# Encoder trunk in fp32: adaLN jobs turned by TensorE and summed by VectorE, and in the down stages turned one unit earlier

**Profiler page.** One profiled execution on the slowest core, in us unless ns is written; L12 is line 12 of the kernel. 1 busy time (PEld: TensorE's weight loads), 2 busy tenths in 40 slices (PEclk: granted clock), 3 DMA queues, 4 the chain that ended last, 5 costly groups with the idle time before them and its releaser, 6 DMA issues.

```text
span 2398.5 us, 45405 instructions
## 1 busy us (share of the span) xinstructions
PE 2318.9 (97%) x18804; PEld 2219.7 (93%) x18804; DVE 1455.9 (61%) x2667; ACT 908.8 (38%) x1968; POOL 306.0 (13%) x369
## 2 busy tenths in 40 slices
PE   7999999999998999999999999998999999999998
PEld 4999999978887999999999999997888789999998
DVE  5477758666667756656566665656666675533223
ACT  4322233355566422222442222333655563222232
POOL 0000002321114300001220000123011161000001
PEclk8999999999999999999999999998999999999999
DMA  8356545422223144545514454541333222433331
GB/s 256 113 167 174 170 127 168 119 69 81 80 74 92 45 133 141 150 120 164 149 44 137 136 159 125 164 127 53 90 103 109 82 80 74 138 97 89 90 92 51
DMA packets 392700, 277.66 MB, mean 116 GB/s; under 512 B 11104, under 2 KB 349824, under 8 KB 392496
## 3 DMA queue, kind: packets, MB, share of 16 engines
q1 hardware_dynamic: 385792, 254.77, 36.4%
q0 software_dynamic: 6704, 19.99, 2.9%
HBM read 263.48 MB, written 12.81 MB: 115 GB/s over the span
## 4 chain that ended last, share of the span: by engine, by line
PE 87%; DVE 7%; ACT 2%; issue 2%; DMA 2%; POOL 0%; SPq 0%; ACTq 0%; DVEq 0%; POOLq 0%
PE lin L1035 64%; PE lin L1292 10%; PE lin L1055 2%; PE ps_s L1344 2%; PE ps_o L1425 2%; PE ps_t L1366 1%; DVE acc L2023 1%; PE ps_t L1315 1%; DMA raw<-in_ffn_w_down 1%; DVE x L2108 1%; PE ps_s L1111 1%; DVE h_lo L2135 1%; DVE neg_max L2458 1%; DVE sums L2070 1%; ACT w_hi L1539 1%
## 5 line engine op out<-in xcount | busy, mean ns | idle before, releaser
L1035 PE MATMUL lin<-h_hi,w_hi 128*128 128x272 f32 x2640 | 568.0, 290 | 3.0 <-ACT work L1619 2.1
L1035 PE MATMUL lin<-h_hi,w_lo 128*128 128x272 f32 x2640 | 565.1, 289 | 0.0
L1035 PE MATMUL lin<-h_lo,w_hi 128*128 128x272 f32 x2640 | 563.0, 288 | 0.0
L1984 DVE TENSOR_TENSOR w_lo<-raw,w_hi 128x1024 fp32r<-128x1024 f32 (+1 forms) x263 | 319.9, 1221 | 311.0 <-ACT w_hi L1539 309.5
L1035 PEld LDWEIGHTS lin<-h_hi,w_hi 128*128 128x128 f32 x2640 | 422.8, 189 | 5.1 <-ACT work L1619 2.8
L1035 PEld LDWEIGHTS lin<-h_lo,w_hi 128*128 128x128 f32 x2640 | 423.4, 189 | 0.0
L1035 PEld LDWEIGHTS lin<-h_hi,w_lo 128*128 128x128 f32 x2640 | 420.6, 189 | 0.0
L1539 ACT ACTIVATE w_hi<-raw 128x1024 fp32r<-128x1024 f32 (+1 forms) x263 | 270.0, 1036 | 181.2 <-DMA raw<-in_ffn_w_down 143.3
L2023 DVE SCALAR_TENSOR_TENSOR acc<-raw,silu_c,acc 128x512 f32<-128x512 f32 x448 | 313.7, 759 | 0.0
L1035 PE MATMUL lin<-act_hi,w_hi 128*128 128x272 f32 x1296 | 284.9, 290 | 5.9 <-DVE w_lo L1984 5.9
L1035 PE MATMUL lin<-act_hi,w_lo 128*128 128x272 f32 x1296 | 283.2, 290 | 0.0
(11 more groups left out here) (327 smaller groups left out, 3454.3 us busy)
## 6 DMA issues: line engine op xcount, KB each, us to landing
raw<-in_w_ada SPq DMA_DIRECT2D x128, 512.0 KB, 3.8
raw<-in_ffn_w_gate SPq DMA_DIRECT2D x88, 512.0 KB, 3.8
raw<-in_ffn_w_up SPq DMA_DIRECT2D x88, 512.0 KB, 3.8
raw<-in_ffn_w_down SPq DMA_DIRECT2D x64, 448.0 KB, 4.2
raw<-in_ffn_w_down SPq DMA_DIRECT2D x32, 512.0 KB, 4.8
raw<-in_w_in_ab SPq DMA_DIRECT2D x24, 512.0 KB, 3.9
raw<-in_w_in_c SPq DMA_DIRECT2D x24, 512.0 KB, 3.8
start_w<-in_w_ada SPq DMA_DIRECT2D x16, 512.0 KB, 12.0
```

Source lines behind the costliest of these rows:

```text
L1035: m = nc.tensor.matmul(out[a], w_tile(w, k), mv[:, k0 + k, half(a)], start=first and k == 0 and n == 0, stop=last and k == u["tiles"] - 1 ...
L1984: nc.vector.tensor_tensor(w_all(w_l, u["tiles"]), raw_all(u, w_l), w_all(w_h, u["tiles"]).bitcast(F32), ALU.subtract).then_inc(lo_done, 1)
```

**Starting point.**

- time, median of 3 runs: 2401.23 us (2400.63 to 2403.25)
- the profiled execution, own time: 2400.34 us
- its span in the profile: 2398.5 us
- PE busy: 2318.9 us (97%)
- DVE busy: 1455.9 us (61%)
- ACT busy: 908.8 us (38%)
- chain that ended last, PE's share: 87%
- PE waits for VectorE's split of the weights (`w_lo` L1984): 6.6 us, 8 times
- VectorE waits for the jobs' sums (L2020, `ps_o` and `ps_t` of L1097): 18.3 us, 9 times
- 300 to 385 us (down part of the first stage): PE, DVE, ACT busy: 84.32, 54.28, 27.08 of 85.00 us

**Reference program.**

```
mod = silu(c) @ w_ada + b_ada                  # c: (2, 1024), w_ada: (1024, 9216) in each layer
h = rmsnorm(x, g_pre) * (1 + mod[scale]) + mod[shift]
x = x + res_w * (1 + mod[gate]) * rmsnorm(out, g_post)
# out: swiglu (w_gate, w_up 1024 x 2816, w_down 2816 x 1024), attention mixer, swiglu
```

**Patch.** The four small matmuls become four transposes of the blocks of `acc` into a whole PSUM bank; VectorE adds the 64 values of each conditioning row with one reduction of 128x512 to 128x8 in `coefs`. In the down parts this step stands behind unit f + 3 and no longer behind unit f + 4; in the gate/up parts it stays where it was. `sel` and its three memsets go, and waits on the count of constants are renumbered.

```diff
-            def sum_job(n, j):
+            def turn_job(n, j):
                 pe.wait_ge(acc_folded, JOB_POS[n] + 1 - len(START))
                 pe.wait_ge(job_coef, JOB_POS[n] - 1)
                 pe.wait_ge(pre_done, 2 * KT * (j + 1))
-                out = job_cols(n)
+                out = job_bank(n)
                 for b in range(JB):
-                    m = nc.tensor.matmul(out[:, 2 * b:2 * b + 2], acc[:, 0, b * P:(b + 1) * P], sel[:],
-                                         start=True, stop=True)
+                    m = nc.tensor.transpose(out[:, b * P:(b + 1) * P], acc[:, 0, b * P:(b + 1) * P], ident[:])
                 m.then_inc(job_summed, 1)
...
             def project(j, kind):
-                sums_behind = {f + 4: n for f, n in DN_JOBS[j].items()} if kind == "ffn" else {}
+                sums_behind = {f + 3: n for f, n in DN_JOBS[j].items()} if kind == "ffn" else {}
...
             def coefs(n):
                 dve.wait_ge(job_summed, JOB_POS[n] + 1)
-                src = job_cols(n).rearrange("p (k g) -> p k g", g=2)
+                if JOB_POS[n] < len(START):
+                    src = start_cols(n).rearrange("p (k g) -> p k g", g=2)
+                else:
+                    src = job_sums[:]
+                    parts = job_bank(n)[:, :].rearrange("p (k g q) -> p k g q", k=JB, g=2)
+                    step(nc.vector.tensor_reduce(src, parts, AX.X, ALU.add))
```

More of the change, by code:

```diff
@@ L305, in program @@
         ident = sb("ident", [P, P])
-        sel = sb("sel", [P, 2])
         mean_w = sb("mean_w", [P, P])
@@ L318, in program @@
         co_tmp = sb("co_tmp", [P, JB, 2])
+        job_sums = sb("job_sums", [P, JB, 2])
         neg_max = sb("neg_max", [P, 10])
@@ L462, in start_rows, with start_cols, job_bank @@
             return start_w[:, JOB_U * i, 0, :]
-        def job_cols(n):
-            i = JOB_POS[n]
-            return (start_bank(i) if i < len(START) else (ps_o, ps_t)[i % 2])[:, 0:2 * JB]
+        def start_cols(n):
+            return start_bank(JOB_POS[n])[:, 0:2 * JB]
+        def job_bank(n):
+            return (ps_o, ps_t)[JOB_POS[n] % 2]
         def square_slot(i):
@@ L855, in _ @@
             nc.gpsimd.memset(zero[:], 0.0).then_inc(pool_const, 1)
-            nc.gpsimd.memset(sel[:], 0.0).then_inc(pool_const, 1)
             for h in range(4):
                 nc.gpsimd.memset(neg_slope[:, h:h + 1], -(2.0 ** (-8.0 * (h + 1) / 4))).then_inc(pool_const, 1)
-            pool.wait_ge(pool_const, 10)
+            pool.wait_ge(pool_const, 9)
             nc.gpsimd.affine_select(out=ident[:], in_=ident[:], compare_op=ALU.not_equal, fill=1.0, base=0,
@@ L863, in _ @@
                                     pattern=[[-1, P]], channel_multiplier=1).then_inc(pool_const, 1)
[L864 to L868, removed]
+            pool.wait_ge(pool_const, 11)
             pool.dma_start(lam_in[:].rearrange("p a d -> p (a d)"),
@@ L1083, in first_cols @@
                 pe.wait_ge(rows_out, i + 1)
-                out = job_cols(START[i])
+                out = start_cols(START[i])
                 for b in range(JB):
@@ L1201, in gate_up @@
                         if not up and f in sums_at:
-                            sum_job(sums_at[f], j)
+                            turn_job(sums_at[f], j)
             def project(j, kind):
                 base = ITEMS * ffn_index(j)
-                sums_behind = {f + 4: n for f, n in DN_JOBS[j].items()} if kind == "ffn" else {}
+                sums_behind = {f + 3: n for f, n in DN_JOBS[j].items()} if kind == "ffn" else {}
                 groups_of = out_order(kind, j)
@@ L1235, in project @@
                         if part == 0 and i in sums_behind:
-                            sum_job(sums_behind[i], j)
+                            turn_job(sums_behind[i], j)
                         if part == 2 and i == 0:
                             mean(j, 0)
-            pe.wait_ge(pool_const, 14)
+            pe.wait_ge(pool_const, 11)
             pe.wait_ge(const_in, 16 * 6)
@@ L1784, in _ @@
             nc.scalar.activation(silu_first[:, 0:2], ps_s[:, 0, 0:16:KT], ACT.Silu).then_inc(silu_c_done, 1)
-            act.wait_ge(pool_const, 10)
+            act.wait_ge(pool_const, 9)
             for m in range(KT):
@@ L2347, in _ @@
             nc.vector.tensor_copy(ada_b[:].rearrange("p l f -> p (l f)"), ps_s[:, 1, 0:144]).then_inc(vec_const, 1)
-            dve.wait_ge(pool_const, 14)
+            dve.wait_ge(pool_const, 11)
             nc.vector.tensor_reduce(sel4[:], ident[:].rearrange("p (g c) -> p c g", c=32)[:, 0:2, :], AX.X, ALU.add)\
@@ L2407, in first_stage @@
                     dve.wait_ge(rel_loaded, 16 * 8)
-                    dve.wait_ge(pool_const, 15)
+                    dve.wait_ge(pool_const, 12)
                     step(nc.vector.memset(rel_bias[0:HD, :, 2 * P - HD:2 * P], NEG))
```

**Outcome.** New time over old: 1.0138, so slower.

The changed kernel takes 2435.23 us (median of four runs, 2428.99 to 2438.38) against 2400.93 us before (2400.1 to 2403.25). The ratio is 1.0138, with a 95% interval of 1.0122 to 1.0154: 1.4% slower, some 34 us. The profiled execution is the quickest of the four, 2428.99 us, with a span of 2427.2 us.

The account below looks back on a forecast made before the run. TensorE was taken to bound the kernel where the change acts, busy 84.32 of 85.00 us in the first down part. Costs of 9.5 and 7 us, less 2 us, gave +14.5 us: 2416 us, between 2407 and 2431.

Parts of the forecast that it names:

- The first job of each stage waits about 3.2 us: Down parts, turn behind unit f + 3: TensorE waits 3.2 us for the fold; three stages pay about 9.5 us.
- The seven later jobs wait 1 us each: Later jobs of the down parts: with VectorE given a lead, TensorE waits about 1 us on average each, 7 us.
- The second job of the second stage had been priced at 5.9 us "alone": Second down part, second job: without VectorE's lead TensorE would wait 5.9 us, the unit between lasting 6 us.
- The turn itself is worth nothing on TensorE: Four passes of two transposes start at the same 0.11 us a pass as the old sum's eight: no gain counted.
- The reductions cost VectorE 0.7 us each and nothing on the path: On VectorE, 61% busy: an estimated 0.7 us per job, some 22 us in all, with nothing added to the sum.
- 2 us of waits for split weights are absorbed: TensorE waits 6.6 us for split weights; 2 us of that was subtracted as VectorE's waits for the sums mostly go.

**Why the prediction was wrong.**

It forecast slower, which was right, at 2416 us between 2407 and 2431; measured were 2435.2 us, 34.3 us more than before where 14.5 had been added up. **The main cause of the outcome is the earlier place of the turn (the four transposes of a job) in the down parts**: TensorE waits ten times, 38.4 us in all, for VectorE's fold, and then works at half clock for some microseconds after most of them. With the new operations kept and the turn put back one unit the kernel takes 2389.5 us; with the old sum and only the place changed it takes 2448.4 us. Step by step:

- **The first job of each stage waits about 3.2 us, 9.5 us in all.** Right: 2.96 us each, 8.9 us. Nothing in front of it had changed, so the fold's lead over the old place, taken from the trace, could be carried over.
- **The seven later jobs wait 1 us each, since the first wait and VectorE's vanished waits give VectorE a lead.** This is the step that failed. They wait 29.6 us, 4.2 us each. A lead can't be kept, because VectorE's rounds are tied to TensorE in two ways at every output tile: ScalarE rounds the next weight only after it has read the tile, and VectorE adds the tile's squares before it goes on. When TensorE falls back, both fall back with it. With both moved later the waits of all seven jobs were gone and all ten summed to 5.2 us, in 2378.9 us (one run); with only the squares moved they summed to 33.7 us, with only the reading of the tile to 32.1. The second job of the second stage had been priced at 5.9 us "alone"; it waited 6.22 us, as if no wait had stood before it.
- **The clock was not in the sum.** A wait of TensorE was priced at its own length. This is the second step that failed, a term left out. Behind a wait of 6.22 us the granted clock was 0.54 over 4.1 us, behind one of 3.87 us 0.50 over 6 us. With useless matmuls in place of the idle time, and the folds hardly sooner, the kernel took 2414.7 us, 20.6 us less. The kernel before pays about 5 us of this as well, behind three waits of 1.5 us for split weights; by the granted clock in the three down parts the lower clock costs 18.8 us in the changed kernel and 5.2 in the one before, 13.6 us more.
- **The turn itself is worth nothing on TensorE.** Wrong: the four transposes of 128x128 fp32 are four rows of the trace, the four old matmuls were eight. The prediction took four rows of a mixer for two transposes, and they were four: in the changed kernel the 128 transposes of 32 jobs are 128 rows. The spacing of jobs in the gate/up parts fell by 0.45 us; over 32 jobs this is 14 us, and the kernel with only the operations changed is 11.5 us faster, with 2 us more waits for split weights.
- **The reductions cost VectorE 0.7 us each and nothing on the path.** The size is right, 0.68 us. The second half holds to within those 2 us.
- **2 us of waits for split weights are absorbed.** They fell by 5.3 us, from 6.6 to 1.3.

Put together from the traces: 8.9 + 29.6 + 13.6 less 14.4 and 5.3 is 32.4 us, against 34.3 by the medians and 28.7 between the spans of the two profiled executions. The two errors on the cost side, 22.6 us of waits and 13.6 us of clock, were larger than the saving that was missed, 14.4 us of the turn and 3.3 us of split weights, and the sum came out too low.

The Trainium skill, page "TensorE: Matmul & The Clock Gate", section "Terms", gives loads and matmuls of trn2 a transpose mode that it calls four times faster for fp32. No run here can show that factor: the traces don't say whether these transposes ran in that mode, and what they replaced was another product, of two columns. Measured were four recorded passes in place of eight, 0.45 us less for each job.

**What to carry to other kernels.**

When a wait is moved in front of a producer, don't credit the producer with a lead from earlier stalls before every in-order program on its path has been followed back: if any of them waits for the stalled engine's own output, the stall is paid again each time. Removing one of two such ties can show little (here 5 to 6 us of 38); take both away before a tie is ruled out. And price an idle stretch of a TensorE that otherwise hardly stops with what its clock does afterwards: here filling 38 us of waits, without shortening them, gave 20.6 us back.

**What was not expected of the hardware.**

A wait of 1.5 us could be enough for the lower clock. The kernel before has three waits of TensorE for split weights in its down parts, of 1.48, 1.53 and 1.48 us, and behind each the clock fell (timeline and window of the second):

```profile
1128.41 0.52 PE L1035 MATMUL lin<-act_hi,w_hi 128*128 128x272 f32 x2 [1.53 <-DVE w_lo L1984]
...
1130.00:1132.00 2.00, 2.00 (x11) 2.00 (x10) 1.89 (x6) 0.00 (x0) 0.00 (x0) 0.50 0.73 211
```

In the changed kernel, after the wait of 2.96 us in the first stage pairs of matmuls started 0.45 us apart until 348, and 0.25 us apart from then on (window of the changed kernel):

```profile
344.17:348.20 4.03, 4.03 (x20) 4.03 (x21) 3.19 (x5) 0.00 (x0) 0.00 (x0) 0.58 0.80 248
```

Yet not every wait was followed by it: from 370 to 376 us, after a wait of 2.39 us, the granted clock is 1.00, and of two waits of 2.30 and 2.31 us one was followed by a turn of 0.66 us and the other by one of 1.12 us, as after the longest waits. This also bears on the spread: the four runs of the changed kernel lie 9.4 us apart, in the order of their granted clocks (0.984, 0.983, 0.982, 0.981), those of the kernel before 3.2 us.
